# Two-layer hybrid attention encoder: VectorE's selection, bias scaling and squares moved between attention jobs

### What is the reference?

```python
# A: bias added to the scores
bias = rel_bias[:, jnp.clip(rel, -REL_CLIP, REL_CLIP) + REL_CLIP]
s = s.astype(jnp.float32) + bias.astype(jnp.float32)
# C: the difference of two softmaxes, then a root-mean-square norm of each head
a = (p[:, :, 0] - lam * p[:, :, 1]).astype(v.dtype)
o = jnp.einsum('bhqk,bkhd->bqhd', a, v)
of = of * lax.rsqrt(jnp.mean(jnp.square(of), -1, keepdims=True) + LN_EPS)
# D: the topk (256) best keys of each query, ties to the lower index
score = jnp.where(causal[None], score, -jnp.inf)
_, sel = lax.top_k(score, topk)
```

### Which lines change?

The selection for the first tile (find and select) runs after job 1 instead of job 4. The scaling of the bias of A's heads 2 and 3 moves from job 4 to job 3, so that `between` of job 4 is empty. The squares of group C's output are taken for tiles 0 to 3 after job 8, as before, and for tiles 4 to 7 after job 10 instead of job 8. Their inverse root moves from job 10 to job 11.

```diff
-FIND_AT = {4: [0], 5: [1], 6: [2], 7: [3], 9: [4], 13: [5]}
-SELECT_AT = {4: [0], 5: [1], 6: [2], 9: [3], 12: [4], 14: [5]}
+FIND_AT = {1: [0], 5: [1], 6: [2], 7: [3], 9: [4], 13: [5]}
+SELECT_AT = {1: [0], 5: [1], 6: [2], 9: [3], 12: [4], 14: [5]}
...
-                if job in (1, 4):
+                if job in (1, 3):
                     for h in range(2):
-                        scale_bias(h if job == 1 else 2 + h)
+                        scale_bias(h + job - 1)
...
-                if job == 8:
-                    square_c(0)
-                    square_c(4)
-                if job == 10:
+                if job in (8, 10):
+                    square_c(0 if job == 8 else 4)
+                if job == 11:
                     then(v_.tensor_scalar(ms[:], ms[:], 1.0 / HD, LN_EPS, ALU.mult, ALU.add))
                     rsqrt(ms[:], 32, rs1[:], rs2[:], rsi)
```

### Where does the old version spend its time?

How to read it: one execution, slowest core, us unless ns; L and a number is a source line. 1 busy time by engine, 2 the same in 40 slices (tenths; PEclk the granted TensorE clock), 3 DMA queues, 4 the chain that set the end, 5 groups by cost and what they waited for, 6 DMA issues and landing times.

```text
span 2784.0 us, 36192 instructions
## 1 busy us (share of the span) xinstructions
PE 2692.3 (97%) x12768; PEld 2109.3 (76%) x12768; DVE 1638.0 (59%) x3330; ACT 996.1 (36%) x2055; POOL 1256.2 (45%) x1170
## 2 busy tenths in 40 slices
PE   8999999999999999999989999999999999999997
PEld 7788557768788888888877875676787888888886
DVE  3787776645544355444948878766354544355448
ACT  2476444442222212222425755443422222212223
POOL 5433700014666566566354346001156666566561
PEclk9999899999999999999999999999999999999999
DMA  4311333623301111101142122345223101111102
GB/s 154 85 49 49 75 84 78 138 88 110 122 25 44 61 61 61 50 14 66 66 125 64 48 68 62 72 107 125 107 91 114 50 21 52 61 61 61 50 20 79
DMA packets 97418, 203.21 MB, mean 73 GB/s; under 512 B 14010, under 2 KB 23162, under 8 KB 96954
## 3 DMA queue, kind: packets, MB, share of 16 engines
q1 hardware_dynamic: 87800, 175.58, 22.5%
q10 hardware_dynamic: 9440, 25.33, 2.5%
HBM read 138.04 MB, written 8.61 MB: 53 GB/s over the span
## 4 chain that ended last, share of the span: by engine, by line
PE 87%; DVE 8%; DMA 1%; issue 1%; SPq 1%; ACT 1%; POOL 0%; ACTq 0%; DVEq 0%; POOLq 0%
PE ps L1237 8%; PE ps L1238 8%; PE ps L1239 8%; PE ps L1124 7%; PE ps L1262 7%; PE ps L1261 7%; PE ps L1263 7%; PE ps L914 4%; PE ps L915 4%; PE ps L916 4%; PE ps L1172 2%; PE ps L1170 2%; PE ps L1171 2%; PE ps L1066 1%; PE ps L1065 1%
## 5 line engine op out<-in xcount | busy, mean ns | idle before, releaser
L870 POOL TENSOR_TENSOR wlo<-wraw,whi 128x512 fp32r<-128x512 f32 (+2 forms) x336 | 442.5, 1317 | 205.2 <-ACT whi L1325 183.3
L868 POOL CAST whi<-wraw 128x512 fp32r<-128x512 f32 (+2 forms) x272 | 180.1, 662 | 762.7 <-DMA wraw<-in_w_out 296.0
L1237 PE MATMUL ps<-xhi,whi 128*128 128x512 f32 x1024 | 406.3, 397 | 3.5 <-DVE xlo L1607 3.5
L1239 PE MATMUL ps<-xhi,wlo 128*128 128x512 f32 x1024 | 406.1, 397 | 0.0
L1238 PE MATMUL ps<-xlo,whi 128*128 128x512 f32 x1024 | 406.1, 397 | 0.0
L2028 DVE TENSOR_TENSOR common<-common,ps 128x512 f32<-128x512 f32 x104 | 69.6, 687 | 460.4 <-PE ps L1263 459.9
L1262 PE MATMUL ps<-wlo,op_hi 128*128 128x512 f32 x784 | 311.9, 398 | 0.0
L1261 PE MATMUL ps<-whi,op_hi 128*128 128x512 f32 x784 | 309.6, 395 | 0.0
L1263 PE MATMUL ps<-whi,op_lo 128*128 128x512 f32 x784 | 308.1, 393 | 0.0
L1474 ACT ACTIVATE probT<-ps 128x512 f32<-128x512 f32 (+2 forms) x456 | 204.8, 456 | 247.0 <-PE ps L1108 73.9
L870 POOL TENSOR_TENSOR wlo<-down_raw,whi 128x512 fp32r<-128x512 f32 x168 | 226.0, 1348 | 99.0 <-ACT whi L1325 92.3
(11 more groups left out here) (249 smaller groups left out, 5492.7 us busy)
## 6 DMA issues: line engine op xcount, KB each, us to landing
wraw<-in_w_up SPq DMA_DIRECT2D x144, 256.0 KB, 3.1
down_raw<-in_w_down SPq DMA_DIRECT2D x112, 256.0 KB, 3.5
wraw<-in_w_in SPq DMA_DIRECT2D x80, 256.0 KB, 2.6
slot<-q_part SPq DMA_DIRECT2D x72, 256.0 KB
slot<-k_part SPq DMA_DIRECT2D x72, 256.0 KB
wraw<-in_w_out SPq DMA_DIRECT2D x64, 256.0 KB, 2.6
slot<-q_part SPq DMA_DIRECT2D x48, 128.0 KB
slot<-k_part SPq DMA_DIRECT2D x48, 128.0 KB
```

What stands on the lines that cost most here:

```text
L870: nc.gpsimd.tensor_tensor(lo, loaded, hi.bitcast(F32), ALU.subtract).then_inc(S["w_lo"], 1)
L1237: mm(ps[:, b, :], wh, xhi[:, k, tok], start=(k == 0), stop=False)
L1239: last = mm(ps[:, b, :], wl, xhi[:, k, tok], start=False, stop=(k == KT - 1))
```

### How long did it take before?

| | |
|---|---|
| median of 3 runs | 2790.61 us (2787.21 to 2791.8) |
| profiled execution | 2785.81 us, span 2784.0 us |
| PE busy | 2692.3 us, 97% |
| DVE busy | 1638.0 us, 59% |
| ACT busy | 996.1 us, 36% |
| POOL busy | 1256.2 us, 45% |
| chain that ended last | PE 87%, DVE 8% |
| mean granted TensorE clock | 0.985 |

### What was expected?

TensorE was taken to bound the attention stage, stalled by VectorE's between-jobs work. Stalls of -2.4 us and a clock part of about -1 us led to a forecast of 2787 us, range 2781 to 2793.

### What happened to the run time?

New time over old: 0.9978, so close to no change.

| | before | after |
|---|---|---|
| median, 14 runs each, side by side | 2786.61 us | 2781.44 us |
| lowest to highest | 2782.91 to 2793.75 | 2777.9 to 2783.78 |
| ratio after / before | | 0.9978, 95% interval 0.9970 to 0.9987 |

The change makes the kernel 0.22% faster: by the ratio 6.1 us of 2786.6, between 3.6 and 8.4 by the interval. The ratio is not the quotient of the two medians, which differ by 5.2 us. The median of the kernel before, 2790.61 us in the first three runs, lies about 4 us lower with more runs.

The account below looks back on a forecast made before the run.

Parts of the forecast that it names:

- the sum of TensorE's stalls: Attention jobs 1, 4 and 8, both layers: 2 x (3.08 - 1.89 - 2.41) = -2.4 us.
- where the stalls go and come: Before the four transposes: job 4's 1.89 us and job 8's 2.41 end, job 1 gains 3.08; jobs 3, 10, 11 cost nothing.
- the size of job 1's stall in the second layer: Job 1's transposes follow VectorE without slack, so the moved find and select stall TensorE 3.08 us, as in the first layer.
- the lower clock's part: Behind the stalls: two drops of 3 us at worst against 5 us saved, about -1 us, between +1 and -5.
- the stretch that the prediction priced at some 2 us: Behind one of the four old stalls: granted clock at 0.55, about 4 us long, worth some 2 us.
- The rival that came out by number: Selection in job 3: VectorE's load counts wherever it stands, so -5 to -6 us against before, same as whole change; no chance given.

### Why was the prediction wrong in size?

The prediction forecast 2787 us from 2790.61, 0.13% faster, and gave 0.65 to a difference within 0.2% and 0.27 to a kernel faster by more; the kernel became 0.22% faster (0.13% to 0.30%), 2781.44 against 2786.61 us. The step that failed is the sum of TensorE's stalls: it came to -2.4 us in the prediction and to -3.4 us in the traces, as one of the two new stalls was priced at 3.08 us and took 2.15.

**The main cause.** TensorE waits less for VectorE ahead of the transposes that prepare the next heads of the attention. They write a PSUM bank that VectorE must first empty, and near the end of each attention job VectorE does its between-jobs work before that. With the squares split over jobs 8 and 10, and nothing else changed, the kernel took 0.29% less (0.20% to 0.38%, about 8.1 us), and the 2.41 us stall of job 8 was gone from both layers. With one more pair of squares in job 8 the stall grew to 4.93 and 4.94 us and the kernel took 0.30% more (0.21% to 0.39%). The split of the squares is the gain; the other half of the change costs: with only the selection and the bias scaling moved, the kernel took 0.13% more (0.04% to 0.22%).

**Right: where the stalls go and come.** The prediction said that job 4's 1.89 us and job 8's 2.41 us end, that job 1 gets a stall because its transposes had no slack, and that jobs 3, 10 and 11 take their new work for nothing. The trace after shows no idle time at those transposes in jobs 4, 8, 10 and 11 and no new wait behind job 3, and 3.09 and 2.15 us in job 1 of the two layers.

**Wrong: the size of job 1's stall in the second layer.** The prediction took the moved selection's 3.08 us as the stall of both layers, from the first layer's rows, and held both new stalls to be longer than any old one. In the second layer of the kernel before, VectorE had already been idle there, waiting for TensorE:

```profile
1696.62 0.18 DVE L1831 RECIPROCAL rinv<-ps 128x4 f32<-128x4 f32 x1 [0.82 <-PE ps L1132]
```

So the moved 3.08 us met slack and gave a stall of 2.15 us. The sum of stalls was -2.4 us in the forecast and 3.09 + 2.15 - 2 x 4.30 = -3.4 us in the traces. With only the selection and the scaling moved, the first layer's stall was 2.16 us as well, so 3.09 is not even that layer's fixed price.

**Too small: the lower clock's part.** The prediction counted the lower clock behind the stalls as about -1 us in all, from the two of four old stalls that showed it in one trace. Over the traces of the six kernels that were timed, 18 stalls on VectorE of 1.89 to 4.94 us stood in these places, and 14 had a stretch of granted clock near 0.5 behind them, in which matmuls take longer (the four transposes 1.11 us in place of 0.66). The Trainium skill, "TensorE: Matmul & The Clock Gate", section "What's actually happening", tells of two levels of the array's clock, 1.2 and 2.4 GHz; the trace agrees, with a granted clock of 0.50 in a window that lies fully in such a stretch and 1.00 outside. The length of a stall alone did not tell whether the clock would fall: it did after 1.89 us in five of six, and did not after 3.09 us.

The kernel before shows the price of one stretch. Its job 8 had the same stall of 2.41 us in both layers, with the lower clock behind it in the first layer only:

```profile
462.62 0.27 PE L1073 MATMUL ps<-ident_r,mr 128*8 128x128 f32 x1 [0.27 <-DVE mr L1816]
...
1809.61 0.66 PE L1043 MATMUL ps<-ident_r,raw 128*128 128x128 f32 x4 [2.41 <-DVE mix L1836]
...
1842.28 0.27 PE L1073 MATMUL ps<-ident_r,mr 128*8 128x128 f32 x1 [0.27 <-DVE mr L1816]
```

The first layer's stall ended at 426.98 us. From the end of the stall to the turned maxima of job 10 the first layer took 462.62 - 426.98 = 35.64 us and the second 1842.28 - 1809.61 = 32.67, so this stretch cost 3.0 us, as the prediction had it. The same comparison behind job 4's stalls gives 0.5 to 3.1 us in five cases; the lowest of them is the stretch that the prediction priced at some 2 us.

Ending 4.8 us of stall gave back 8.1 us (5.6 to 10.6), and adding 5.05 us cost 8.4 us (5.9 to 10.9), so a microsecond taken or added was worth some 1.7, by the intervals 1.2 to 2.2. The granted clock of the timed runs accounts for the rest within the noise. Over 32 runs of the kernel before it lay between 0.983 and 0.987, and the time fell by some 2.4 us for each 0.001 that it rose. At that price the difference of the mean clocks, added to the stalls of the traces, gives a time within the measured interval for every kernel; the clock's part is an estimate from the unrounded means, uncertain by about 1 us.

| against the kernel before | stalls, us | mean clock | clock's part, us | sum, us | measured, us |
|---|---|---|---|---|---|
| whole change | -3.4 | +0.0005 | -1.3 | -4.7 | -6.1 (-8.4 to -3.6) |
| selection and scaling alone | +0.5 | -0.0009 | +2.1 | +2.6 | +3.6 (+1.1 to +6.1) |
| squares alone | -4.8 | +0.0006 | -1.4 | -6.2 | -8.1 (-10.6 to -5.6) |
| one pair of squares more | +5.0 | -0.0017 | +4.0 | +9.0 | +8.4 (+5.9 to +10.9) |
| whole change, selection in job 3 | -4.3 | +0.0009 | -2.2 | -6.5 | -5.3 (-8.1 to -2.8) |

For the whole change the clock's part is near the prediction's -1 us, so the larger miss is in the stalls. That the clock of the timed runs differed behind these very stalls is not shown, since each kernel has one trace.

**The rest.** The forecast's range, 2781 to 2793 us, held the time only at its lower end, by 0.4 us. Of the 5.6 us between 2787 and the measured 2781.44, some 4 come from its start, the 2790.61 us of three runs, while the kernel before takes 2786.24 us by 32. The six traces differ outside the attention stage as well, by up to 4.2 us (2127.8 to 2132.0), so a change of this size is read from the stage and from many runs, not from two spans.

**The rival that came out by number.** Putting the selection into job 3 in place of job 1 was expected to beat the whole change by 2 to 5 us and did not: 0.19% less than before (0.10% to 0.29%) against 0.22%. The wait changed its place: 2.17 us per layer at the next job's scores, which need banks that VectorE's maxima free, in place of 3.09 and 2.15 us at the transposes.

### What carries over to other kernels?

An engine that is idle two fifths of the time, as VectorE is here, can still set the pace where its program order puts long work ahead of a release that the busy engine needs. Read the slack of each place from the trace, as the length of the work less the stall that it made: here 3.92 - 1.89 = 2.0 us in job 4, 5.02 - 2.41 = 2.6 in job 8, 3.92 - 2.15 = 1.8 in job 1 of the second layer, and 6.30 - 2.17 = 4.1 in job 3, which has no such transposes at its end; work is then cut to fit the places. Where TensorE's clock falls behind short stalls, price a stall at more than its length (here some 1.7 us for 1 us). Read every layer's rows: job 1 of the first layer had the same slack, 4.86 - 3.09 = 1.8 us, but the same work took 0.94 us longer there than in the second.

### What did the hardware show beyond that?

The 0.94 us between job 1's stalls go with GpSimd's work. Some operations of VectorE on data in SBUF that start while GpSimd adds two tiles last until GpSimd's addition is done (the maxima, read from PSUM, kept their 0.69 us beside it). In the kernel after, VectorE's scaling of 256 columns took 1.29 us in the first layer, ending 0.15 us after GpSimd's addition (313.44 to 314.63), and 0.35 in the second, where GpSimd had finished (1688.71 to 1689.90).

```profile
313.44 1.19 POOL L816 TENSOR_TENSOR raw<-raw,turn 128x512 f32<-128x512 f32 x1
...
1688.71 1.19 POOL L816 TENSOR_TENSOR raw<-raw,turn 128x512 f32<-128x512 f32 x1
```

```profile
313.49 1.29 DVE L1769 TENSOR_SCALAR bias_a<-bias_a,far 128x256 f32<-128x256 f32 x1
...
1690.26 0.35 DVE L1769 TENSOR_SCALAR bias_a<-bias_a,far 128x256 f32<-128x256 f32 x1
```

The same wait falls on an operation of four elements: in the kernel before, the combining of the maxima took 1.07 us in the second layer's job 1 (1693.69 to 1694.76) beside GpSimd's addition from 1693.57 to 1694.75, and 0.16 us at its shortest. A wait there delays the maxima and TensorE with them, and does not lengthen the stall behind the selection: with only the selection and the scaling moved, the first layer's combining took 1.13 us, the scaling 0.35, and the stall was 2.16 us. The Trainium skill, "SBUF — State Buffer", section "Who interferes with whom", says that the two engines share one pair of ports as an exclusive lock, for operations of VectorE with two SBUF inputs or in a two-port mode. The durations agree with it, 1.29 us in place of 0.35 and 1.07 in place of 0.16.
